# Decoder trunk on eight cores: keys never formed, dense chunks spread evenly

### What does this kernel compute?

```python
u = n @ w_in                      # n: (256, 2048) normed tokens
q, k, v = jnp.split(u_b, 3, axis=-1)          # 16 heads of 128 each
z = jnp.einsum('bthd,bshd->bhts', qb, k, preferred_element_type=jnp.float32) * scale
mask = key_pos[None, :] < q_pos[:, None]
log_not_beta = jnp.where(mask, jax.nn.log_sigmoid(-z), 0.0)
later = lax.cumsum(log_not_beta, axis=3, reverse=True) - log_not_beta
a = jnp.where(mask, jnp.exp(jax.nn.log_sigmoid(z) + later), 0.0)
o = jnp.einsum('bhts,bshd->bthd', a.astype(v.dtype), v)
```

### Which lines change?

The scores of head h are q_h k_h^T with k_h = n W_h. Instead of forming k_h, the kernel multiplies the own tokens' queries by the transposed key weights, q_h W_h^T (32 x 2048, a light product of one chunk: four matmuls over 128 rows, one for each column tile), turns it with four transposes and lays four heads side by side into a block of 128 columns. Such a block takes the place of a weight chunk in a dense product "ka" with the normed tokens; its result is transposed and copied as four heads' scores. There are 4 such products instead of 16 for the keys. The key weights are stored transposed, with the same bytes. The order changes too: after one query part comes dt, then the other query parts; the key chunks follow, two before each light part; the values come ahead of the keys' products where those aren't ready, then x; dense products are dealt by estimated TensorE work, evenly over the stage. A ring buffer is freed by the count of the chunk that used it, since "ka" uses none. `work` and `xdt` move to a place where the rounded rest of a block can share their bytes.

```diff
@@ -54,6 +54,16 @@
 
 UP_LAG = 2
 
+
+KEY_HEADS = 4
+KEY_GROUPS = HEADS // KEY_HEADS
+
+
+
+LIGHT_CHUNK_WORK = 1.1
+TURN_WORK = 1.1
+DENSE_WORK = 7.3
+
 COL_A = 0
 COL_B = 3 * D
 COL_Z = 6 * D
@@ -120,30 +130,59 @@
         heavies.append((kind, i))
         return ("heavy", len(heavies) - 1)
 
-    items += [light("q", g) for g in range(4)] + [heavy("dt", 0)]
+
+    items += [light("q", 0), heavy("dt", 0), light("q", 1)]
 
     narrow = [("z", g) for g in range(8)] + [(k, g) for k in ("ga", "gb", "gc") for g in range(4)]
-    rest = []
-    for kind, g in [("cm", 0), ("cm", 1)] + [(k, g) for g in range(4) for k in ("c", "hid", "b")]:
-        rest.append((kind, g))
+    rest = [("cm", 0), ("cm", 1)] + [(k, g) for g in range(4) for k in ("c", "hid", "b")]
+    mixed = [("q", 2), ("q", 3)]
+    for kind, g in rest:
+        mixed.append((kind, g))
         if kind != "b":
-            rest += narrow[:2]
+            mixed += narrow[:2]
             del narrow[:2]
-    rest = [light(k, g, width=64 if k in ("cm", "c", "hid") else 32) for k, g in rest + narrow]
-    rest += [light("bra", g) for g in range(4)]
-    dense = [("k", h) for h in range(HEADS)] + [("v", h) for h in range(HEADS)]
+    mixed += narrow + [("bra", g) for g in range(4)]
+
+    keys_of_head = [("k", h) for h in range(HEADS)]
+    lights_in_order = mixed[:3]
+    for entry in mixed[3:]:
+        lights_in_order += keys_of_head[:2] + [entry]
+        del keys_of_head[:2]
+    dense = [("v", h) for h in range(HEADS)]
     for g in range(GROUPS):
         dense += [("x", 5 * g + r) for r in range(5)]
-    n = 0
-    for i, item in enumerate(rest):
-        items.append(item)
-
-
-        share = (i + 1) / (len(rest) - 1)
-        upto = min(len(dense), round(len(dense) * share * (1 + 0.2 * (1 - share))))
-        for kind, at in dense[n:upto]:
-            items.append(heavy(kind, at))
-        n = max(n, upto)
+
+    def chunks_of(kind):
+        return 1 if kind == "k" else KD // KPC
+
+    def width_of(kind):
+        return 64 if kind in ("cm", "c", "hid") else 32
+
+    def light_work(kind):
+        return LIGHT_CHUNK_WORK * (width_of(kind) // 32) * chunks_of(kind) + TURN_WORK
+
+    work = sum(light_work(k) for k, _ in lights_in_order[:-1]) + DENSE_WORK * (len(dense) + KEY_GROUPS)
+    chunks = sum(chunks_of(k) for k, _ in lights_in_order[:-1]) + len(dense)
+    pace = work / chunks
+    ahead, grouped, groups_made = 0.0, [], 0
+    for kind, g in lights_in_order:
+        items.append(light(kind, g, width=width_of(kind), chunks=chunks_of(kind)))
+        ahead += light_work(kind) - pace * chunks_of(kind)
+        if kind == "k" and g % KEY_HEADS == KEY_HEADS - 1:
+            grouped.append((len(items), g // KEY_HEADS))
+        while ahead + (DENSE_WORK - pace) / 2 < 0:
+            if grouped and len(items) >= grouped[0][0] + 2:
+
+                items.append(heavy("ka", grouped.pop(0)[1]))
+                groups_made += 1
+                ahead += DENSE_WORK
+            elif dense and (dense[0][0] == "v" or groups_made == KEY_GROUPS):
+
+                items.append(heavy(*dense.pop(0)))
+                ahead += DENSE_WORK - pace
+            else:
+                break
+    assert not dense and not grouped, (dense, grouped)
     items += [light("brb", g) for g in range(4)] + [light("brc", g, chunks=SSD_W // P // KPC) for g in range(4)]
     last_mixed = len(items) - 8
 
@@ -162,11 +201,11 @@
         if kind == "dt":
             at(slot, "dt", 0)
             at(slot + 2, "decay_sums", 0)
-        if kind == "k":
-            at(slot + 1, "scores", j)
         if kind == "v":
             at(slot + 1, "vturn", j)
-            if j == HEADS - 1:
+        if kind == "ka":
+            at(slot + 1, "scores", j)
+            if j == KEY_GROUPS - 1:
                 for n in range(3):
                     at(slot + 2 + n, "stick", n)
                 at(slot + 5, "stick_sum", 0)
@@ -213,10 +252,18 @@
 
 
 CHUNK_OF = {}
+DONE_OF = {}
+USED_OF = []
 N_CHUNKS = 0
+_done = 0
 for _side, _i in [e for e in PLAN if e[0] in ("light", "heavy")]:
     CHUNK_OF[_side, _i] = N_CHUNKS
-    N_CHUNKS += LIGHTS[_i].chunks if _side == "light" else 1
+    for _ in range(LIGHTS[_i].chunks if _side == "light" else 1):
+        _done += 1
+        if _side == "light" or HEAVIES[_i][0] != "ka":
+            USED_OF.append(_done)
+            N_CHUNKS += 1
+    DONE_OF[_side, _i] = _done
 
 
 GATHERS = [e for e in PLAN if e[0] in ("expert_down", "expert_up")]
...
@@ -288,8 +336,6 @@
         xpad = [sb(f"xpad{i}", [P, T + CONV_S - 1]) for i in range(X_BUFS)]
         xc = [sb(f"xc{i}", [P, T]) for i in range(X_BUFS)]
         kv_sb = [sb(f"keys_or_values{i}", [P, T]) for i in range(2)]
-        xdt_both = sb("xdt", [P, 2, TB, TPG * P])
-        xdt = [xdt_both[:, i, :, :] for i in range(2)]
         w_ssd = [sb(f"w_ssd{i}", [P, TB, HPG, OWN]) for i in range(2)]
         z_sb = sb("z_sb", [P, TB, HEADS, OWN])
         qT = sb("qT", [P, HEADS, OWN])
@@ -367,6 +413,13 @@
         at_w = at_n + 2 * KD * T * 4
         w_hi = [place(f"w_hi{i}", [P, CHUNK], at_w + 4 * CHUNK * i, F32R) for i in range(2)]
         rows_late = [place(f"rows_late{i}", [P, CHUNK], at_w + 4 * CHUNK * i) for i in range(2)]
+
+        at_x = at_w + 2 * 4 * CHUNK
+        work = place("attention_work", [P, 2 * TB * WIDE], at_x)
+        xdt_both = place("xdt", [P, 2, TB, TPG * P], at_x + 4 * CHUNK)
+        xdt = [xdt_both[:, i, :, :] for i in range(2)]
+        by_head = [work[:, :], xdt_both[:, :, :, :].rearrange("p i b c -> p (i b c)")]
+        by_head_lo = [place(f"by_head_lo{i}", [P, CHUNK], at_x + 4 * CHUNK * i, F32R) for i in range(2)]
         at_c = [at_n]
 
         def scratch(name, shape, dt=F32):
@@ -489,7 +542,7 @@
                 def load(n, source):
                     if n >= RING:
 
-                        sp.wait_ge(used, n - RING + 1)
+                        sp.wait_ge(used, USED_OF[n - RING])
                     sp.dma_start(ring[n % RING][:, 0:source.shape[-1]], source).then_inc(full[n % RING], 16)
 
                 for i in range(4):
...
@@ -548,7 +602,7 @@
                         pass
                     elif n < others + RING:
 
-                        pool.wait_ge(used, N_CHUNKS - RING + n - others + 1)
+                        pool.wait_ge(used, USED_OF[N_CHUNKS - RING + n - others])
                     elif n < len(row_places):
 
                         pool.wait_ge(tok_cast, 5)
@@ -592,8 +646,22 @@
                         return yaT[:, :, :]
                     return n_own[:, :, 64 - l.width:64]
 
+                def key_light(i):
+
+                    l, n = LIGHTS[i], CHUNK_OF["light", i]
+                    pe.wait_ge(taken["act"], TAKEN_OF[last_light("q")][1])
+                    pe.wait_ge(parts_done, i - 1)
+                    wait_chunk(n)
+                    for c in range(4):
+                        last = mm(light_sum[i % 2][32 * c:32 * c + 32, :], qT[:, l.part, :],
+                                  ring[n % RING][:, c * WIDE:(c + 1) * WIDE], True, True)
+                    last.then_inc(used, 1)
+
                 def light(i):
                     l, n0 = LIGHTS[i], CHUNK_OF["light", i]
+                    if l.kind == "k":
+                        key_light(i)
+                        return
                     f = features(l)
                     if l.kind == "query" and l.part == 0:
 
...
@@ -630,6 +703,7 @@
 
                         pe.wait_ge(dense_out, d - 1)
                     o = heavy_sum[d % 2]
+                    low = by_head_lo[j % 2] if kind == "ka" else w_lo[n % RING]
 
                     pe.wait_ge(hi_done, d + 1)
                     for k in range(KD):
@@ -637,7 +711,7 @@
                            k == 0, False)
                     pe.wait_ge(lo_done, d + 1)
                     for k in range(KD):
-                        last = mm(o[:, 0:T], w_lo[n % RING][:, k * P:(k + 1) * P], n_parts[:, k, 0, :], False, k == KD - 1)
+                        last = mm(o[:, 0:T], low[:, k * P:(k + 1) * P], n_parts[:, k, 0, :], False, k == KD - 1)
                     last.then_inc(used, 1)
 
                 def dt_sums(event):
...
@@ -840,7 +913,7 @@
                 nc.scalar.activation(pick_tok[:, :], con(C_SUM32, 32), ACT.Copy).then_inc(pick_ready, 1)
 
                 def light(i):
-                    act.wait_ge(used, CHUNK_OF["light", i] + LIGHTS[i].chunks)
+                    act.wait_ge(used, DONE_OF["light", i])
                     if i >= 2:
 
                         act.wait_ge(turned, i - 1)
...
@@ -916,7 +995,7 @@
 
                         flat = work[:, 0:WIDE * TB]
                         if i == 0:
-                            act.wait_ge(z_done, HEADS)
+                            act.wait_ge(z_done, KEY_GROUPS)
                             step(nc.scalar.activation(flat, z_sb[:, :, :, :].rearrange("p b h t -> p (b h t)"), ACT.Abs))
                         else:
```

(55 more changed lines are left out.)

9 lines of the change are left out of this document (5 added, 4 removed).

### What does the profiler show before the change?

The page is one execution under the profiler, slowest core; times in us unless marked ns, Lnnn a source line. Parts: engine busy times, 40 slices in busy tenths (PEclk is TensorE's granted clock), DMA queues, the critical chain, the costliest instruction groups (busy, mean ns, idle before and its releaser), DMA issues.

```text
span 1250.6 us, 14337 instructions; the slowest of 8 cores (1239.4 to 1250.6 us)
## 1 busy us (share of the span) xinstructions
PE 1026.3 (82%) x5944; PEld 607.4 (49%) x5944; DVE 472.7 (38%) x804; ACT 319.4 (26%) x395; POOL 72.1 (6%) x79
## 2 busy tenths in 40 slices
PE   4699999999999999999999899977666785565555
PEld 2168676766766776676676667513111251110000
DVE  3114233333334645566555655302000015643433
ACT  3123323233236432354434443101000031000001
POOL 0000000000000000000000000000000015332220
PEclk8659999999999979999999998756555575666565
DMA  9989999999999959999999999998999999999997
GB/s 290 343 287 300 324 344 318 317 344 335 339 345 346 312 177 335 336 329 327 333 339 338 336 339 341 341 342 309 340 347 339 339 345 325 340 342 330 341 342 274
DMA packets 56656, 408.55 MB, mean 327 GB/s; under 512 B 6288, under 2 KB 6288, under 8 KB 7312
## 3 DMA queue, kind: packets, MB, share of 16 engines
q1 hardware_dynamic: 47088, 339.50, 80.0%
q0 software_dynamic: 9216, 67.11, 15.6%
q10 hardware_dynamic: 288, 1.03, 0.3%
HBM read 407.35 MB, written 0.26 MB: 326 GB/s over the span
## 4 chain that ended last, share of the span: by engine, by line
PE 54%; DMA 35%; DVE 5%; ACT 3%; issue 3%; POOL 0%; SPq 0%; DVEq 0%; ACTq 0%; POOLq 0%
PE heavy_sum L564 30%; PE front L564 18%; DMA ring<-peer_up,expert_u 11%; PE side L564 5%; DMA ring<-w_out 5%; DMA ring<-w_brc 4%; DMA ring<-w_brb 3%; DMA ring<-w_v 3%; DMA ring<-w_q 3%; ACT w_hi L883 3%; DMA ring<-w_x 2%; DMA ring<-w_query 2%; DMA ring<-w_k 1%; DVE xc L1243 1%; DMA x_then_values<-window 1%
## 5 line engine op out<-in xcount | busy, mean ns | idle before, releaser
L564 PE MATMUL heavy_sum<-n_parts,w_hi 128*128 128x512 f32 x1152 | 296.0, 411 | 30.4 <-ACT w_hi L883 30.4
L564 PEld LDWEIGHTS heavy_sum<-n_parts,w_hi 128*128 128x128 f32 x1152 | 222.0, 198 | 82.2 <-issue 36.9
L1019 DVE TENSOR_TENSOR w_lo<-ring,w_hi 128x2048 fp32r<-128x2048 f32 x72 | 165.1, 2293 | 137.8 <-ACT w_hi L883 136.6
L564 PE MATMUL front<-ring,n_own 128*32 128x512 f32 (+1 forms) x1216 | 187.5, 638 | 17.1 <-DMA ring<-w_q 11.5
L564 PEld LDWEIGHTS heavy_sum<-n_parts,w_lo 128*128 128x128 f32 x1152 | 149.1, 193 | 5.7
L564 PE MATMUL heavy_sum<-n_parts,w_lo 128*128 128x256 f32 x1152 | 150.6, 284 | 0.0
L883 ACT ACTIVATE w_hi<-ring 128x2048 fp32r<-128x2048 f32 x72 | 137.1, 1904 | 32.4 <-DMA ring<-w_v 17.6
L564 PEld LDWEIGHTS front<-ring,n_own 128*32 128x32 f32 (+1 forms) x1216 | 49.1, 121 | 124.1 <-issue 91.4
L847 ACT ACTIVATE parts<-front 128x512 f32<-128x512 f32 x58 | 34.2, 590 | 259.4 <-PE front L564 259.3
L875 ACT ACTIVATE half_sum<-heavy_sum 128x256 f32<-128x256 f32 x72 | 27.5, 382 | 253.1 <-PE heavy_sum L564 253.1
L564 PEld LDWEIGHTS front<-constants_sb,parts 128*128 128x128 f32 x464 | 73.4, 241 | 21.0 <-issue 20.6
(11 more groups left out here) (216 smaller groups left out, 687.3 us busy)
## 6 DMA issues: line engine op xcount, KB each, us to landing
ring<-w_x SPq DMA_DIRECT2D x40, 1024.0 KB, 13.7
ring<-w_z SPq DMA_DIRECT2D x32, 1024.0 KB, 10.7
ring<-w_brc SPq DMA_DIRECT2D x32, 1024.0 KB, 19.1
ring<-w_q SPq DMA_DIRECT2D x16, 1024.0 KB, 19.8
ring<-w_k SPq DMA_DIRECT2D x16, 1024.0 KB, 12.8
ring<-w_c SPq DMA_DIRECT2D x16, 1024.0 KB, 11.1
ring<-w_v SPq DMA_DIRECT2D x16, 1024.0 KB, 13.2
ring<-w_hid SPq DMA_DIRECT2D x16, 1024.0 KB, 11.4
```

The lines of the kernel that those rows point to most:

```text
L564: return nc.tensor.matmul(o, l, r, start=start, stop=stop, skip_group_check=True)
L1019: v.tensor_tensor(w_lo[n % RING][:, :], ring[n % RING][:, :], w_hi[d % 2][:, :].bitcast(F32), ALU.subtract).then_inc(lo_done, 1)
```

### How long did it take before?

| | us |
|---|---|
| median of 3 runs | 1255.04 (1254.68 to 1259.48) |
| the profiled execution's own time | 1252.61 |
| its span, slowest core | 1250.6 |
| spans of the 8 cores | 1239.4 to 1250.6 |
| TensorE busy | 1026.3 (82%) |
| VectorE busy | 472.7 (38%) |
| ScalarE busy | 319.4 (26%) |
| moved by DMA | 408.55 MB, 327 GB/s on average |

### Did it help?

Faster: a run takes 1.3% less time than it did.

| | before | after |
|---|---|---|
| median | 1257.26 us | 1238.56 us (1237.60 to 1240.79, 4 runs) |
| ratio after / before | | 0.9867, 95% interval 0.9829 to 0.9905 |
| profiled execution | 1252.61 us | 1238.32 us |
| its spans by core | 1239.4 to 1250.6 us | 1226.5 to 1236.5 us |
| TensorE busy | 1026.3 us | 976.2 us |

The change makes the kernel 1.3% faster: 1255.04 us, the time the forecast started from, became 1238.56, 16.5 us less. The forecast was 1218 us, 37 us less, with a range of 1200 to 1240. The time lies inside the range and the direction is right, but the gain is less than half of the one forecast. In some executions of every one of these kernels the cores of one die run at a lower clock and take some per cent longer; they are left out of the ratios and of the medians in the table of the experiments, while the 1257.26 above has one of 1301.52 us among its four.

What follows compares the result with a forecast made beforehand. The prediction took weight stream and TensorE as limits in turns up to about 800 us, then the stream alone, ending the stage at 753 us. Ideal gain 47 us, less 10 for stalls: 1255 - 37 = 1218 us, range 1200 to 1240.

Steps and rivals of the forecast that it cites:

- Who sets the pace before: Up to about 800 us, weight stream (343 GB/s or so) and TensorE limit in turns; at 94:125 TensorE sets the pace.
- The work removed: In the stage to 800 us, 12 of 72 dense products go (75 us), 16 key products come (31 us): TensorE gives up 44.
- the forecast's 725 us: TensorE's work in the stage after: 738 us less 44, and some 30 us of work before that.
- 753 us: Earliest stage end by loads: 241 chunks of 1.05 MB at 340 GB/s, 743 us, after some 10 us of inputs.
- What that saving is worth: Stage then bound by its loads, later work only moves earlier: ideal gain 47 us, 10 kept back, so 37.
- The 800 us: Stage end before the change, where TensorE's busy digits fall from 9; the ideal gain of 47 us starts there.
- 340 GB/s: Stream rate assumed for all 241 chunks of the stage, giving 743 us of loads.
- The attention block: Within the stage: ring nearly empty, so some 10 us without a freed chunk should no longer stop the loads.
- The rival, a lower clock: TensorE waits more; 16 of 64 dense products at 0.58 clock add 99 us, kernel near 1279 us; slower had chance 0.05.

Runs made afterwards that it cites:

- the order alone: Kernel before with only the new start, values first and even dealing; keys still 16 dense products: 1276.10 us, 0.9975 of the kernel before on the second chip.
- the lighter products alone: Whole change, but with the old start (four query parts, then dt) and old dealing rule: 1266.83 us, 0.9954 of the kernel before on the second chip.
- attention in four: Whole change with its 64 attention matmuls as four blocks of 16 on successive places: 1248.67 us, 0.9829 of the kernel before on the second chip.

### Why was the prediction right in its direction and wrong in its size?

**Who sets the pace before: right for the part, and confirmed.** The forecast took TensorE for the limit where the ring is full and the stream for the limit elsewhere. With the whole change the rate at 62:94 us went from 287 to 339 GB/s and at 94:125 us from 299 to 346, and over 60:340 us (medians of the 8 cores) from 326.5 to 337. From 490 to 800 us the stream already did 336.5 GB/s before, with its DMA engines busy for 0.99 of the time, so there was next to nothing to win there; it does 339 now.

**The work removed: right.** The forecast had 75 us less for the 12 dense products taken out and 31 us more for the 16 key products and their turns, 44 less in all. A key product and its turn measured 1.78 us against the forecast 1.96. TensorE's busy time in the first 800 us fell by 37.7 us between the slowest cores and by 32 us between the medians of the cores; the high half of a dense product, which went from 4.11 to 4.32 us, takes some 13 us of it back over 60 products. From 62 to 800 us TensorE was idle for 33 of 738 us, which the forecast's 725 us counted as work; as 753 us of loads were its bound, nothing came of that.

**What that saving is worth: this is the step that failed.** The forecast let the stage end at 753 us instead of 800. Both ends were off. The 800 us was the time at which TensorE left the stage; the loads run up to seven chunks ahead of it and carry the rest of the kernel. By its bytes (255.8 MB at 323 GB/s) the stage was in at 792 us, so 8 us of the gain were never there. And the 753 us stood for 340 GB/s from 10 us on. The stage did 330 GB/s on average, which puts its bytes in at 775 us, 22 us later; of these the forecast had kept back only 10. 8 and 12 us are the 20.5 us between the forecast and the measurement. By the rates of the slowest core after the change the 22 us come, as an estimate, to 3 for the first 10 us (214 GB/s), 3 for 10:60 us (322), 10 for the attention block at 350:400 (272), and 6 for the rest, which did 335 at 100:350 and 338 at 400:750 instead of 340. The main cause of the measured outcome is thus the rise of the stream from 323 to 330 GB/s over 800 us, which is worth 792 - 775 = 17 us against 16.5 measured in time and 16.4 us at the first branch C load of the slowest core (14.8 by the medians of the cores). It rose because TensorE, with 12 dense products less and the others dealt evenly, holds the stream back less between 60 and 490 us: 326.5 to 337 GB/s at 60:340, 302.5 to 318.5 at 340:490.

**TensorE is out of the way, and more relief buys next to nothing.** A kernel that left out 15 of 16 low matmuls of every dense product, some 100 us of TensorE work, took 1238.08 us, though on another chip, and its first branch C load (median of the cores) came 2.6 us earlier. Its DMA engines were busy for 0.99 and 1.00 of the time at 100:400 and 400:750 us. So 332 GB/s over the first 800 us, which that kernel did, is about what this stream can do with the ring, the start and the attention block as they are. The forecast took its 340 GB/s from single slices (up to 346); with TensorE relieved the stream did 331 GB/s at 100:400 and 338 at 400:750.

**The attention block: wrong.** The forecast had the ring nearly empty there, so that 10 us without a freed chunk would not stop the loads. They stopped all the same. Before, then after, where the last column is the rate; the row at 10:60 us is for the new start, further down:

```profile
core 7: us, PE busy (x) PEld busy (x) DVE busy (x) ACT busy (x) POOL busy (x), PEclk, DMA share, GB/s
10.00:60.00 50.00, 35.29 (x160) 13.96 (x160) 15.51 (x24) 12.39 (x17) 0.00 (x0) 0.71 1.00 343
...
400.00:450.00 50.00, 47.56 (x261) 35.98 (x258) 27.68 (x46) 20.60 (x22) 0.95 (x1) 0.87 0.79 267
```

```profile
core 6: us, PE busy (x) PEld busy (x) DVE busy (x) ACT busy (x) POOL busy (x), PEclk, DMA share, GB/s
355.00:360.00 5.00, 5.00 (x29) 5.00 (x29) 0.00 (x0) 0.00 (x0) 0.00 (x0) 0.59 0.97 336
360.00:365.00 5.00, 5.00 (x23) 4.63 (x25) 1.03 (x3) 0.00 (x0) 0.95 (x1) 0.50 0.28 95
365.00:370.00 5.00, 5.00 (x14) 1.34 (x12) 2.61 (x5) 2.22 (x2) 0.00 (x0) 0.54 0.16 26
370.00:375.00 5.00, 5.00 (x27) 2.06 (x24) 1.85 (x2) 0.60 (x1) 0.00 (x0) 1.00 0.92 308
350.00:400.00 50.00, 48.38 (x287) 35.94 (x289) 17.89 (x33) 14.03 (x17) 0.95 (x1) 0.86 0.83 272
10.00:60.00 50.00, 38.21 (x213) 25.19 (x212) 16.73 (x29) 16.64 (x21) 0.00 (x0) 0.79 0.97 322
```

The block left 267 GB/s in 50 us before and 272 after, which is (343 - 272) / 343 x 50 = 10 us of loads. Averages hid that the ring swings: a light part takes four chunks in 3.6 us, two dense products take two chunks in some 13 us. The block began at 352.35 us and took 10.4. Part of the ring had landed by then, the rest landed in some 9 us, and at 365:370 the rate was 26 GB/s. The load queue waited up to 15.2 us for a freed chunk there, longer than the block, since a turn and the first chunk of the next light part come behind it. The block ends at the lower clock (0.50 at 360:365), and the next light part ran its first 5 us at 0.54. With the same matmuls in four pieces and both kernels on one chip, the cores' rates at 350:400 us went from 269 to 308 GB/s to 327 to 338, and the time from 1256.09 to 1248.67 us, though the spread of the executions leaves the size of that gain open.

**The rival, a lower clock: scarcely seen.** The forecast let it end near 1279 us if 16 of 64 remaining dense products ran at half clock (there are 60). The clock over the first 800 us was 0.92, and 0.93 before, and the high matmul's mean rose from 412 to 427 ns, 4.11 to 4.32 us a product and about 13 us over 60. That this cost nothing is argued from the DMA engines, busy for 0.98 of the first 800 us, and from the kernel without most low products, which lost nothing at a clock of 0.81 to 0.86.

**Which part of the change did it.** This was not asked by the forecast, which gave all to the lighter products. On one chip the order alone measured 0.9975 of the time before (0.9920 to 1.0031), the lighter products alone 0.9954 (0.9915 to 0.9993), both 0.9867 (0.9759 to 0.9974). By these intervals the parts could still add up plainly. The rates say why they may not: at 60:340 and at 490:800 us (medians of the cores, same chip) the order alone did 332.5 and 324.5 GB/s, the products alone 322 and 333.5, both together 334.5 and 334.5. Each part alone leaves the stream held back in one part of the stage. The Trainium skill, in "Perfetto Trace Analysis", section "Optimization Strategy", says that a kernel with several regimes may gain by interleaving them besides tuning each. The runs here agree, with an addition: the interleaving alone brought nothing that could be measured while the dense products were as heavy as before.

**The new start: a cost that the forecast left out.** It kept 10 us back for stalls at the start and around attention, and let the new order cost nothing. With dt behind one query part instead of four, the stream does 322 GB/s at 10:60 us on the slowest core where it did 343, (343 - 322) / 343 x 50 = 3 us. By the medians of the cores the kernels without this start did 332.5 GB/s on one chip and 341.5 and 342.5 on two others, those with it 317.5 to 321 on the one and 317.5 to 323 on the others.

**Left open.** The new dealing was not run without the new start. What holds the stream at 334 to 339 GB/s with its DMA engines busy all the time was not isolated. That attention in four gains 7.4 us in time but 4.5 us at the first branch C load has a likely reason: the profiled execution of the whole change on that chip was a quick one for most of its cores (their median span was 1244.2 us, and 1249.6 and 1252.2 in the two others).

### What carries over to other kernels?

Where a stream and an engine take turns as the limit, price a saving on the stream's own position (bytes in by when, first load of the next stage), not on when the engine leaves the stage, and take the stream's ceiling from a long stretch in which the DMA engines are busy all the time, not from the best slices: the kernel before had one from 490 us on, at 336.5 GB/s. A buffer ring is emptied and filled by the order of the work: a block that frees nothing stops the loads once what was left to land has landed, even where the engine has slack on average, and splitting the block is cheap. Making one regime lighter and dealing the work evenly may be worth more together than apart (1.3%, against 0.5% and 0.25%, with intervals that don't exclude a plain sum): look at what each part of a stage does before judging a part of the change by itself, over all cores, and mind a block that moves from one part to the other.

### What did the runs show of the hardware?

Taking work from TensorE while the stream stays the limit lowers its clock. Over 400:750 us the mean granted clock (1.0 is the level of 2.4 GHz, 0.5 that of 1.2) fell from 0.96 to 0.82 on the slowest core when 15 of 16 low matmuls of each dense product went, at 100:800 TensorE stood idle before high matmuls for 78.2 us instead of 56.1, and the mean high matmul went from 427 to 468 ns. The low matmuls took 116.1 us there and then 16.2, 100 us less, but TensorE's busy time fell only from 625.3 to 585.4 us. The two kernels ran on different chips; a kernel with all its low matmuls on the second one's chip had 0.96 and 426 ns. The Trainium skill describes this in "TensorE: Matmul & The Clock Gate", section "HAM oscillation — how this bites in real kernels": waits for data between short groups of matmuls let TensorE fall back to its lower clock again and again. This trace agrees in kind, with a mean of 0.82 between the two levels, and with one difference in what it costs: here the time was not lost, as the stream was the limit.

Chips differ in the rate of a stream that nothing holds back. With the DMA engines busy for 0.995 of 490:800 us or more, the changed kernel's loads did 339 GB/s on one chip and 334.5 on another (medians of the 8 cores), and the kernel took 1238.56 and 1256.09 us there, at clocks of about 0.81 on both. A gain of 1% can be judged only between kernels on one chip.
